# First stage by thirds of the columns: a new order on VectorE, TensorE and the loads

## The chip, the cores and the metric

The kernel runs on the 8 cores of one Trainium2 chip. Each core runs the same program on its own share of the tokens and exchanges nothing with the others. A time is device microseconds (us) of the slowest core; a profile is one execution, taken on the slowest core, and its times count from the first instruction.

## What is computed

One layer of an encoder: a modulated RMS norm, an input projection shared by a state-space group and an attention group, an output projection, a gated convolutional feed-forward network, a final norm. The change is in the first three lines of this cut, which make the input of the projection:

```python
mod = silu(c) @ w_ada + b_ada            # 6 sections, one vector per stream (prompt, sample)
sh_m, sc_m, g_m, sh_f, sc_f, g_f = split(mod, 6)
h = x * rsqrt(mean(x * x) + eps) * norm_mix_w * (1 + sc_m) + sh_m
z, xbc, dt, q, k, v = split(h @ w_in)
...                                      # conv, state-space scan, differential attention
x = x + g_m * (concat(y_ssd, y_att) @ w_out)
x = x + g_f * conv_ffn(rmsnorm(x) * norm_ffn_w * (1 + sc_f) + sh_f)
y = rmsnorm(x) * final_norm_w
```

## The kernel before

Features lie on the 128 partitions, tokens in the columns. x is eight tiles of 128 features (`XT`, k = 0 to 7) by T = 1044 columns: 1024 prompt tokens in eight slots, 4 in between, 16 of the sample. A bank of TensorE's accumulator takes a third, TG = 348 columns, so all projections go by three groups of 348.

The large products are exact to float32 by splitting: an operand a is rounded to a narrower a_hi, and a_lo = a - a_hi. One step of a product is then three passes over 348 columns (`chunk`, L512 to L518): hi by hi, hi by lo, lo by hi. A weight unit (128 output features by all 1024 inputs) is rounded on ScalarE (`w_hi`, L1461); its rest `weights_lo` is made on GpSimd (L1722), that of unit 1 on VectorE (L1123). The same is done to the modulated x: `h_hi` on ScalarE (L1492), `h_lo` on VectorE (`mod_lo`, L1105).

The first stage makes h while units 0 and 1 are already being multiplied, tile by tile. For tile k:

- TensorE multiplies silu(c) by chunk k of w_ada (`ada_products`, L546), VectorE copies the rows out (`ada_row`, L1075), TensorE adds and turns them (`ada_sum`, L578), VectorE adds the bias (`ada_out`, L1081) and makes the scale (L1099). The last two are `mods(k)`; a drain then raises mod_ready.
- VectorE multiplies the tile by the reciprocal root of the mean square (`x_norm`, L1069). That root comes once, from squares of all eight tiles summed on TensorE by a product with ones (L536) and a logarithm and an exponential on ScalarE (L1465, L1466).
- ScalarE scales and shifts the tile (L1489, two pieces with different vectors) and rounds it (L1492).
- VectorE subtracts (L1105). TensorE then runs the nine passes of unit 0 and the nine of unit 1 (`first_unit`).

Every engine runs its own list of instructions in the written order, and a wait holds all that stands behind it. Before the change, VectorE's list for tile k is x_norm(k), ada_row(k), mod_lo(k-1), mods(k); TensorE's is ada_products(k+2), unit 0 of tile k, ada_sum(k+2), unit 1 of tile k; ScalarE's is modulation and rounding of tile k, with the rounding of unit 1 ahead of tile 1 and that of unit 2 ahead of tile 6. `fill(n)` issues n products whose results nobody reads (L529).

All loads of the stage go through SyncE's queue in the order of L446 to L472: the condition, x in four pieces of two tiles with all constants after the second, unit 0, the feature columns (`COL`: norm weights, biases, convolution weights), chunks 0 and 1 of w_ada, unit 1, chunks 2 and 3, five small setup loads, chunks 4 to 7, the state h0, unit 2 and so on. Chunks 6 and 7 reuse the buffers of 0 and 1 and wait for their products. The wait `setup_in` (VectorE's `setup_rows` after tile 7's mods, and the bias product of tile 6 on TensorE, L611) counts the setup loads.

After the stage TensorE goes on with unit 2 and the rest of the projection, for which tile by tile waits no longer exist.

Of the kernel before, what the change touches and what calls it, by code (L numbers as in the profile page):

```python
# [126 lines left out]
def build():  # L127
# [172 lines left out]
    with ctx:  # L300
# [116 lines left out]
        def _(sp):  # L417
# [28 lines left out]
            sp.dma_start(CIN[:, :, :], a["c_t"]).then_inc(sem("cond_in"), 16)  # L446
            for i in range(4):
                sp.dma_start(XT[:, 2 * i:2 * i + 2, :], a["x_t"][:, 2 * i:2 * i + 2, :]).then_inc(sem(f"x_in{i}"), 16)
                if i == 1:
                    sp.dma_start(CONST[:, :], const_dram[:, :]).then_inc(sem("cond_in"), 16)  # L450
# [16 lines left out]
            for c in range(4, NFIRST):  # L467
                ada_in(c)
            setup(H0T[:, :], a["h0_t"])
            unit_in(2)  # L470
# [1428 lines left out]
```

## Time and profile before

| | us |
|---|---|
| median of 3 runs | 498.49 (498.06 to 499.08) |
| the profiled execution | 497.71 |
| its span, slowest core (others from 491.7) | 496.2 |
| TensorE busy, of the span | 462.6 (93%) |
| VectorE busy | 227.6 (46%) |
| ScalarE busy | 179.2 (36%) |
| GpSimd busy | 56.9 (11%) |
| TensorE's share of the chain that ended last | 78% |

The span runs from the first to the last instruction of that core; the profiled execution's own time has 1.5 us around it. Busy time of TensorE counts pipelined matmuls to their modelled ends, so 93% does not mean that the array is used at 93% of its peak. The chain that ended last is followed back from the last instruction to whatever released it; its shares say which engine held the end, stage by stage.

### The profile page before, as it was taken

What the parts mean: (1) busy time and instruction counts of PE and PEld (TensorE: products, weight loads), DVE (VectorE), ACT (ScalarE), POOL (GpSimd) and SP (SyncE); (2) the same over time, 40 slices, a digit from 0 to 9 for tenths busy, and PEclk for the clock granted to TensorE, in tenths of its full rate; (3) what the DMA queues carried; (4) which work ended last, traced back from release to release, by engine and by line L of the source; (5) the groups of instructions that cost most, each with busy time, mean ns of one, the idle gap of its engine ahead of it and who ended that gap; (6) DMA issues with size and microseconds to landing.
All of it is one profiled execution on the core that took longest, in us unless ns stands there. A gap on an engine that the chain in (4) does not pass through costs nothing.

```text
span 496.2 us, 9545 instructions; the slowest of 8 cores (491.7 to 496.2 us)
## 1 busy us (share of the span) xinstructions
PE 462.6 (93%) x3349; PEld 403.2 (81%) x3349; DVE 227.6 (46%) x525; ACT 179.2 (36%) x444; POOL 56.9 (11%) x41
## 2 busy tenths in 40 slices
PE   0799989999989999999999999999999999999992
PEld 0467778988878888898887656689999999999992
DVE  1457759754441111231230278734577777761211
ACT  2664553342124121302312235442365565551000
POOL 0020212202001011222335211000000000000000
PEclk9999999999989999999999999999999999999997
DMA  7999510676595636270344201988999988883003
GB/s 196 326 324 314 183 41 1 171 198 190 144 274 174 209 126 185 84 244 1 127 128 137 68 1 50 286 291 258 331 346 341 316 280 259 260 253 127 1 1 50
DMA packets 26031, 90.54 MB, mean 182 GB/s; under 512 B 3324, under 2 KB 6352, under 8 KB 24192
## 3 DMA queue, kind: packets, MB, share of 16 engines
q1 hardware_dynamic: 24960, 88.38, 56.7%
q0 software_dynamic: 480, 1.24, 0.7%
q10 hardware_dynamic: 544, 0.30, 0.5%
q8 instruction: 28, 0.46, 0.4%
q14 instruction: 19, 0.16, 0.1%
HBM read 88.06 MB, written 1.85 MB: 181 GB/s over the span
## 4 chain that ended last, share of the span: by engine, by line
PE 78%; DVE 6%; DMA 5%; ACT 5%; issue 4%; SPq 1%; DVEq 0%; ACTq 0%
PE PS L522 34%; PE PS L516 7%; PE PS L517 6%; PE PS L518 6%; DMA x_T<-x_t 4%; PE PS L554 3%; PE PS L819 3%; PE PS L820 3%; PE PS L821 3%; ACT x_T L1489 2%; PE PS L510 2%; PE PS L856 2%; ACT h_hi L1492 2%; DMA w_ada_late<-w_ada 1%; PE PS L693 1%
## 5 line engine op out<-in xcount | busy, mean ns | idle before, releaser
L522 PE MATMUL PS<-ffn_in,tail_weights 128*128 128x150 f32 x704 | 90.4, 290 | 0.0
L522 PEld LDWEIGHTS PS<-ffn_in,tail_weights 128*128 128x128 f32 x704 | 90.2, 189 | 0.0
L516 PE MATMUL PS<-h_hi,weights_hi 128*128 128x348 f32 x240 | 81.4, 339 | 1.0 <-DVE h_lo L1105 1.0
L517 PE MATMUL PS<-h_lo,weights_hi 128*128 128x348 f32 x240 | 77.8, 324 | 0.0
L518 PE MATMUL PS<-h_hi,weights_lo 128*128 128x348 f32 x240 | 77.6, 324 | 0.0
L1722 POOL TENSOR_TENSOR weights_lo<-weights_raw,weights_hi 128x1024 fp32r<-128x1024 f32 x17 | 42.9, 2524 | 208.3 <-ACT weights_hi L1461 208.2
L516 PEld LDWEIGHTS PS<-h_hi,weights_hi 128*128 128x128 f32 x240 | 45.6, 190 | 11.9 <-issue 11.8
L517 PEld LDWEIGHTS PS<-h_lo,weights_hi 128*128 128x128 f32 x240 | 45.7, 191 | 0.0
L518 PEld LDWEIGHTS PS<-h_hi,weights_lo 128*128 128x128 f32 x240 | 45.7, 190 | 0.0
L522 PE MATMUL PS<-g_T,tail_weights 128*128 128x148 f32 x352 | 44.5, 289 | 0.0
L522 PEld LDWEIGHTS PS<-g_T,tail_weights 128*128 128x128 f32 x352 | 44.4, 190 | 0.0
L1153 DVE SCALAR_TENSOR_TENSOR conv_acc<-conv_in,feature_cols,conv_acc 128x1044 f32<-128x1044 f32 x18 | 29.3, 1629 | 1.9
L1461 ACT ACTIVATE weights_hi<-weights_raw 128x1024 fp32r<-128x1024 f32 x18 | 19.0, 1054 | 29.4 <-PE PS L821 16.1
L819 PE MATMUL PS<-weights_hi,h_hi 128*128 128x512 f32 x64 | 26.3, 411 | 0.0
L820 PE MATMUL PS<-weights_lo,h_hi 128*128 128x512 f32 x64 | 25.2, 394 | 0.0
L821 PE MATMUL PS<-weights_hi,h_lo 128*128 128x512 f32 x64 | 25.2, 394 | 0.0
L536 PE MATMUL PS<-x_squares,CONST 128*128 128x348 f32 x24 | 10.0, 574 | 16.1 <-DMA CONST<-shape_constants 14.9
L1507 ACT ACTIVATE k_T<-PS 128x348 f32<-128x348 f32 x12 | 5.5, 461 | 49.5 <-PE PS L518 49.4
L522 PEld LDWEIGHTS PS<-h_own,weights_raw 128*128 128x128 f32 x160 | 20.9, 189 | 2.9 <-issue 2.9
L522 PE MATMUL PS<-h_own,weights_raw 128*128 128x150 f32 (+1 forms) x160 | 22.8, 296 | 0.0
L1670 ACT ACTIVATE full_squares<-x_own_T 128x150 f32<-128x150 f32 (+1 forms) x16 | 5.2, 328 | 48.1 <-DVE x_own_T L1440 37.0
L536 PEld LDWEIGHTS PS<-x_squares,CONST 128*128 128x128 f32 x24 | 5.5, 242 | 19.3 <-issue 18.3
(285 smaller groups left out, 668.0 us busy)
## 6 DMA issues: line engine op xcount, KB each, us to landing
tail_weights<-weights SPq DMA_DIRECT2D x74, 512.0 KB, 8.9
w_ada_late<-w_ada SPq DMA_DIRECT2D x32, 512.0 KB, 5.1
weights_raw<-weights SPq DMA_DIRECT2D x28, 512.0 KB, 6.8
w_ada<-w_ada SPq DMA_DIRECT2D x8, 1024.0 KB, 22.7
x_T<-x_t SPq DMA_DIRECT2D x4, 1044.0 KB, 13.0
k_cache_T<-k_cache_t SPq DMA_DIRECT2D x1, 1024.0 KB, 7.5
v_cache_rows<-v_cache SPq DMA_DIRECT2D x1, 1024.0 KB, 12.0
x_own_T<-x_t SPq DMA_DIRECT2D x1, 600.0 KB, 14.8
```

The lines of the kernel that those rows point to most:

```text
L516: pe.matmul(out, wh[:, ws], hi, start=start, stop=False)
L517: pe.matmul(out, wh[:, ws], lo, start=False, stop=False)
L518: return pe.matmul(out, wl[:, ws], hi, start=False, stop=stop)
L522: return pe.matmul(out, raw_slot(n)[:, i * P:(i + 1) * P], v, start=start, stop=stop)
L536: mm = pe.matmul(PS[:, g, 0:TG], C("ones"), SQ[2 * (j % 2)][:, g * TG:(g + 1) * TG], start=(j == 0), stop=(j == 3))
L554: mm = pe.matmul(PS[32 * j:32 * j + 32, 6, 256 * e:256 * (e + 1)], CT[:, 4 * h + j, COND0 - 2 * c:COND0 - 2 * c + 32], LA[i % 3][:, j, :], ...
L819: pe.matmul(out, h, wh[:, ws], start=(k == 0), stop=False)
L820: pe.matmul(out, h, wl[:, ws], start=False, stop=False)
L821: mm = pe.matmul(out, l, wh[:, ws], start=False, stop=(k == KT - 1))
L1153: step(ve, ve.scalar_tensor_tensor(out=A, in0=X[:, t:t + T], scalar=COL[:, w0 + t:w0 + t + 1], in1=A, op0=ALU.mult, op1=ALU.add), "dve_ste ...
L1461: mark(ac.activation(w_slot(n)[0][:, :], raw_slot(n)[:, :], ACT.Copy), "w_hi")
L1722: mark(gp.tensor_tensor(wl[:, :], raw_slot(n)[:, :], wh[:, :].bitcast(F32), ALU.subtract), "w_lo")
```

## The change

The list of the stage is reordered on four engines, and most of its instructions are cut into three thirds of 348 columns:

- Loads: only the constants that the stage reads (eps, cond_sum, ones, ident; 273 of the columns) come early, after x tiles 0 and 1; x tiles 6 and 7 come in three loads of 348 columns each; chunk 0 of w_ada and the first 73 feature columns come ahead of unit 0; all w_ada chunks come ahead of the setup loads, to which the rest of the constants and of the feature columns are added (NSETUP 6 to 8).
- Squares of tiles 6 and 7, the sum's last passes, the reciprocal root, x_norm of tile 0, modulation, rounding and subtraction of every tile: by thirds, each with its own semaphore count. TensorE waits per third.
- VectorE: for tiles 3 to 7 the order is ada_row(k), x_norm(k), mods(k), mod_lo(k-1). For tiles 0 to 2 it is written out. weights_lo of unit 0 moves from GpSimd to VectorE; for units 0 and 1 the slice of 128 columns for tile 0 is made first, the other 896 later.
- TensorE: eight fills before the first ada products; unit 0 of tile k now stands ahead of ada_products(k+2), and ada_sum(k+2) follows the first third of unit 1.

The diff, cut to its core (the merged semaphores of the mask and the cache loads, and the renamed waits, are left out):

```diff
+    c = {**{k: c[k] for k in EARLY}, **c}
+EARLY = ("eps", "cond_sum", "ones", "ident")
...
-                e.wait_ge(sem("w_lo"), SPLIT_AT[n] + 1)
+                e.wait_ge(sem("w_lo"), SPLIT_AT[n] + 3)
...
+            for i in range(3):
+                sp.dma_start(XT[:, 2 * i:2 * i + 2, :], a["x_t"][:, 2 * i:2 * i + 2, :]).then_inc(sem(f"x_in{i}"), 16)
+                if i == 0:
+                    sp.dma_start(CONST[:, 0:CONST_CUT], const_dram[:, 0:CONST_CUT]).then_inc(sem("cond_in"), 16)
+            for g in range(3):
+                cols = slice(g * TG, (g + 1) * TG)
+                sp.dma_start(XT[:, 6:8, cols], a["x_t"][:, 6:8, cols]).then_inc(sem(X_PIECE[g]), 16)
+
+            ada_in(0)
+            sp.dma_start(COL[:, 0:COL_CUT], a["cols"][:, 0:COL_CUT]).then_inc(sem("cols_in"), 16)
             unit_in(0)
-            sp.dma_start(COL[:, :], a["cols"]).then_inc(sem("cols_in"), 16)
-            ada_in(0)
             ada_in(1)
             unit_in(1)
-            for c in range(2, 4):
+            for c in range(2, NFIRST):
                 ada_in(c)
             setup(ONEHOT[:, :], onehot_dram[:, :])
             setup(RELB[:, :], a["rel_bias"])
             setup(LQK[:, :, :], a["lambdas"].unsqueeze(0).to_broadcast([P, 4, DK]))
             setup(HB[:, 0:3, :], a["heads"].unsqueeze(0).to_broadcast([P, 3, HS]))
             setup(WDT[:, :, :], a["w_dt"])
-            for c in range(4, NFIRST):
-                ada_in(c)
+            setup(CONST[:, CONST_CUT:], const_dram[:, CONST_CUT:])
+            setup(COL[:, COL_CUT:], a["cols"][:, COL_CUT:])
             setup(H0T[:, :], a["h0_t"])
...
+            def first_unit(n, k, summed=None):
+
+                if k == 0 and n == 1:
+                    pe.wait_ge(sem("w_lo"), 2)
+                elif k == 1:
                     weights_ready(pe, n)
                 for g in range(3):
+                    if n == 0:
+                        pe.wait_ge(sem("mod_lo"), 3 * k + g + 1)
+                    if n == 0 and k == 0:
+                        pe.wait_ge(sem("w_lo"), 1)
                     cols = slice(g * TG, (g + 1) * TG)
                     mm = chunk(PS[:, BANK[3 * n + g], 0:TG], n, k, HH[:, k, cols], HL[:, k, cols], k == 0, k == KT - 1)
                     if k == KT - 1:
                         mark(mm, "proj")
+                    if g == 0 and summed is not None:
+                        ada_sum(summed)
 
             pe.wait_ge(sem("cond_silu"), 1)
-            for c in range(2):
-                ada_products(c)
-                fill(2)
-                ada_sum(c)
-                fill(5 - c)
-            for k in range(KT):
+            fill(8)
+            ada_products(0)
+            fill(2)
+            ada_sum(0)
+            fill(5)
+            ada_products(1)
+            first_unit(0, 0, 1)
+            ada_products(2)
+            first_unit(1, 0)
+            first_unit(0, 1, 2)
+            ada_products(3)
+            first_unit(1, 1, 3)
+            for k in range(2, KT):
+                first_unit(0, k)
                 if k + 2 < NFIRST:
                     ada_products(k + 2)
-                if k == 0:
-                    fill(2)
-                first_unit(0, k)
-                if k + 2 < NFIRST:
-                    ada_sum(k + 2)
                 elif k + 2 == NFIRST:
 
                     pe.wait_ge(sem("ada_out"), NFIRST)
                     pe.wait_ge(sem("setup_in"), 16 * NSETUP)
                     mark(pe.matmul(PS[0:NH, 7, 128:512], RELB[:, :], ONEHOT[:, :], start=True, stop=True), "bias_vec")
-                first_unit(1, k)
+                first_unit(1, k, k + 2 if k + 2 < NFIRST else None)
...
+            def mod_lo(k, g0=0, g1=3):
+                for g in range(g0, g1):
+                    cols = slice(g * TG, (g + 1) * TG)
+                    ve.wait_ge(sem("mod_hi"), 3 * k + g + 1)
+                    mark(ve.tensor_tensor(HL[:, k, cols], XT[:, k, cols], HH[:, k, cols].bitcast(F32), ALU.subtract), "mod_lo")
+
+            def first_w_lo(n, c0, c1):
+                ve.wait_ge(sem("w_hi"), n + 1)
+                mark(ve.tensor_tensor(WLs[n][:, c0:c1], WRAW[n][:, c0:c1], WHs[n][:, c0:c1].bitcast(F32), ALU.subtract), "w_lo")
 
             def mods(c):
                 ada_out(c)
                 scale(AM, 1, "norm_mix", c, c + 1)
                 ve.drain().then_inc(sem("mod_ready"), 1)
 
+            for g in range(3):
+                cols = slice(g * TG, (g + 1) * TG)
+                ve.wait_ge(sem("x_sd"), g + 1)
+                mark(ve.tensor_tensor(XT[:, 0, cols], XT[:, 0, cols], RST[:, cols], ALU.mult), "x_normed")
             ve.wait_ge(sem("cols_in"), 16)
             ada_row(0)
+            first_w_lo(0, 0, P)
             mods(0)
-            ve.wait_ge(sem("x_sd"), 1)
-            x_norm(0)
+            x_norm(1)
+            mod_lo(0, 0, 1)
             ada_row(1)
-            x_norm(1)
+            mod_lo(0, 1, 2)
             mods(1)
-            mod_lo(0)
-            ve.wait_ge(sem("w_hi"), 2)
-            ve.wait_ge(sem("w_lo"), 1)
-            mark(ve.tensor_tensor(WLs[1][:, :], WRAW[1][:, :], WHs[1][:, :].bitcast(F32), ALU.subtract), "w_lo")
-            for k in range(2, NFIRST):
+            mod_lo(0, 2, 3)
+            first_w_lo(1, 0, P)
+            x_norm(2)
+            first_w_lo(0, P, D)
+            mod_lo(1, 0, 1)
+            ada_row(2)
+            mod_lo(1, 1, 2)
+            mods(2)
+            mod_lo(1, 2, 3)
+            first_w_lo(1, P, D)
+            for k in range(3, NFIRST):
+                ada_row(k)
                 x_norm(k)
-                ada_row(k)
+                mods(k)
                 mod_lo(k - 1)
-                mods(k)
             setup_rows()
...
+            for g in range(3):
+                cols = slice(g * TG, (g + 1) * TG)
+                ac.wait_ge(sem(X_PIECE[g]), 16)
+                ac.wait_ge(sem("sq_used"), 2)
+                mark(ac.activation(SQ[2][:, cols], XT[:, KT - 2, cols], ACT.Square), "sq")
+            for g in range(3):
+                ac.wait_ge(sem("sq_used"), 4 + g)
+                rstd(RST[:, g * TG:(g + 1) * TG], PS[:, g, 0:TG], D, "x_sd")
             w_hi(0)
-            ac.wait_ge(sem("sq_used"), 4)
-            rstd(RST[:, :].rearrange("p (g n) -> p g n", g=3), PS[:, 0:3, 0:TG], D, "x_sd")
             for k in range(KT):
                 if k == 1:
                     w_hi(1)
                 if k == 6:
                     w_hi(2)
                 ac.wait_ge(sem("mod_ready"), k + 1)
-                ac.wait_ge(sem("x_normed"), k + 1)
-                for c0, c1, c in ((0, SEQ + GAP, 0), (SEQ + GAP, T, 1)):
+
+                def mod_x(c0, c1, c):
                     mark(ac.activation(XT[:, k, c0:c1], XT[:, k, c0:c1], ACT.Identity, bias=MOD[:, 0, k, c:c + 1],
                                        scale=AM[:, k, c:c + 1]), "mod_x")
-                ac.wait_ge(sem("mod_x"), 2 * (k + 1))
-                mark(ac.activation(HH[:, k, :], XT[:, k, :], ACT.Copy), "mod_hi")
+
+                def mod_hi(g, done):
+                    ac.wait_ge(sem("mod_x"), 4 * k + done)
+                    mark(ac.activation(HH[:, k, g * TG:(g + 1) * TG], XT[:, k, g * TG:(g + 1) * TG], ACT.Copy), "mod_hi")
+
+                ac.wait_ge(sem("x_normed"), norm_at(k, 0))
+                mod_x(0, TG, 0)
+                ac.wait_ge(sem("x_normed"), norm_at(k, 1))
+                mod_x(TG, 2 * TG, 0)
+                mod_hi(0, 1)
+                ac.wait_ge(sem("x_normed"), norm_at(k, 2))
+                mod_x(2 * TG, SEQ + GAP, 0)
+                mod_x(SEQ + GAP, T, 1)
+                mod_hi(1, 2)
+                mod_hi(2, 4)
...
-            w_lo(0)
-            gp.wait_ge(sem("w_lo"), 2)
+            gp.wait_ge(sem("w_lo"), 4)
```

## Rows read from the trace of the kernel before

**Rows 1.** Busy time by stretch: first stage, one tile. start:end, length, busy (count), granted clock, DMA.

```profile
36.17:72.36 36.19, 33.48 (x251) 27.57 (x251) 24.31 (x41) 20.37 (x26) 3.19 (x2) 1.00 0.55 189
40.54:45.03 4.49, 4.49 (x39) 3.69 (x39) 3.00 (x6) 2.46 (x4) 0.00 (x0) 1.00 0.97 334
```

**Rows 2.** Chain that ended last, in order of time: start, us, what, line.

```profile
4.03 18.27 DMA x_T<-x_t
...
44.10 0.17 DVE mod_cols L1081
44.35 0.17 DVE scale_mix L1099
...
44.77 1.54 ACT x_T L1489 x2
46.40 1.09 ACT h_hi L1492
47.58 0.55 DVE h_lo L1105
...
48.74 0.17 DVE mod_cols L1081
...
68.06 1.26 DVE h_lo L1105
69.46 0.39 PE PS L516
```

**Rows 3.** TensorE in order of time: start, us, line, operation, shapes, [idle before].

```profile
14.94 6.06 PE L536 MATMUL PS<-x_squares,CONST 128*128 128x348 f32 x12 [14.94 <-DMA CONST<-shape_constants]
...
25.27 1.99 PE L536 MATMUL PS<-x_squares,CONST 128*128 128x348 f32 x6 [0.45 <-DVE x_squares L1056]
...
27.20 1.07 PE L546 MATMUL PS<-w_ada,cond_silu_T 128*32 128x256 f32 x16
...
29.41 1.36 PE L529 MATMUL PS<-CONST 128*128 128x128 f32 x10
...
43.43 0.40 PE L516 MATMUL PS<-h_hi,weights_hi 128*128 128x348 f32 x1
...
45.03 1.07 PE L546 MATMUL PS<-w_ada,cond_silu_T 128*32 128x256 f32 x16
...
66.42 0.80 PE L611 MATMUL PS<-bucket_of_distance,rel_bias_rows 32*4 32x384 f32 x2
```

**Rows 4.** VectorE in order of time.

```profile
12.22 1.25 DVE L1056 TENSOR_TENSOR x_squares<-x_squares,x_squares 128x1044 f32<-128x1044 f32 x1 [9.09 <-ACT x_squares L1472]
...
29.66 0.16 DVE L1081 TENSOR_TENSOR mod_cols<-PS,feature_cols 128x4 f32<-128x4 f32 x1 [0.83 <-PE PS L578]
...
31.91 0.42 DVE L1075 COPY mod_rows<-PS 128x256 f32<-128x256 f32 x1 [0.31 <-PE PS L546]
32.25 1.24 DVE L1069 TENSOR_TENSOR x_T<-x_T,x_rstd 128x1044 f32<-128x1044 f32 x1
...
46.31 0.42 DVE L1075 COPY mod_rows<-PS 128x256 f32<-128x256 f32 x1 [0.35 <-PE PS L546]
...
49.35 1.25 DVE L1069 TENSOR_TENSOR x_T<-x_T,x_rstd 128x1044 f32<-128x1044 f32 x1 [0.19 <-DVE scale_mix L1099]
...
65.27 0.23 DVE L1060 TENSOR_TENSOR lambda_vectors<-lambda_vectors 128x64 f32<-128x64 f32 x1 [0.26 <-DVE scale_mix L1099]
```

**Rows 5.** ScalarE in order of time.

```profile
31.69 1.53 ACT L1489 ACTIVATE x_T<-x_T,mod_cols,scale_mix 128x1028 f32<-128x1028 f32 x2 [2.03 <-DVE x_T L1069]
...
56.66 1.05 ACT L1461 ACTIVATE weights_hi<-weights_raw 128x1024 fp32r<-128x1024 f32 x1
...
72.52 1.15 ACT L1503 ACTIVATE conv_in<-PS 128x348 f32<-128x348 f32 x3
```

**Rows 6.** GpSimd and VectorE around 58 us, in order of time.

```profile
57.85 2.50 POOL L1722 TENSOR_TENSOR weights_lo<-weights_raw,weights_hi 128x1024 fp32r<-128x1024 f32 x1 [30.51 <-ACT weights_hi L1461]
...
58.28 2.09 DVE L1099 SCALAR_TENSOR_TENSOR scale_mix<-mod_cols,feature_cols 128x2 f32<-128x2 f32 x1
```

More of the change, by code:

```diff
@@ L410, in build, with norm_at @@
         OUT_BANK = [0, 1, 2, 3, 6, 0, 1, 2]
-        NSETUP = 6
+        NSETUP = 8
+        X_PIECE = ("x_in3", "x_in4_or_mask", "x_in5_or_caches")
+        def norm_at(k, g):
+            return g + 1 if k == 0 else 3 + k
         block = ctx.enter_context(nc.Block())
@@ L444, in late_in @@
                 sp.dma_start(LA[i % 3][:, :, :], piece.rearrange("p (k n) -> p k n", k=4)).then_inc(sem(f"ada_in{i % 3}"), 16)
[L446 to L450, printed above, removed]
             def setup(dst, src):
                 sp.dma_start(dst, src).then_inc(sem("setup_in"), 16)
+            sp.dma_start(CIN[:, :, :], a["c_t"]).then_inc(sem("cond_in"), 16)
+            for i in range(3):
[7 more added lines that the diff above has]
+            sp.dma_start(COL[:, 0:COL_CUT], a["cols"][:, 0:COL_CUT]).then_inc(sem("cols_in"), 16)
             unit_in(0)
-            sp.dma_start(COL[:, :], a["cols"]).then_inc(sem("cols_in"), 16)
-            ada_in(0)
             ada_in(1)
             unit_in(1)
-            for c in range(2, 4):
+            for c in range(2, NFIRST):
                 ada_in(c)
@@ L1045, in _ @@
             ch(ve.memset(YZ[:, :, :], 0.0))
-            for j in range(4):
+            for j in range(3):
                 A, B = SQ[2 * (j % 2)], SQ[2 * (j % 2) + 1]
-                if j == 3:
-                    ve.wait_ge(sem("x_in3"), 16)
-                    ve.wait_ge(sem("sq_used"), 2)
-                    step(ve, ve.tensor_tensor(B[:, :], XT[:, KT - 1, :], XT[:, KT - 1, :], ALU.mult), "dve_step")
-                    ve.wait_ge(sem("sq"), KT - 1)
-                else:
-                    ve.wait_ge(sem("sq"), 2 * j + 2)
-                mark(ve.tensor_tensor(A[:, :], A[:, :], B[:, :], ALU.add), "sq_pair")
+                ve.wait_ge(sem("sq"), 2 * j + 2)
+                mark(ve.tensor_tensor(A[:, :], A[:, :], B[:, :], ALU.add), "sq_pair")
+            for g in range(3):
+                cols = slice(g * TG, (g + 1) * TG)
+                ve.wait_ge(sem(X_PIECE[g]), 16)
+                ve.wait_ge(sem("sq_used"), 2)
+                step(ve, ve.tensor_tensor(SQ[3][:, cols], XT[:, KT - 1, cols], XT[:, KT - 1, cols], ALU.mult), "dve_step")
+                ve.wait_ge(sem("sq"), KT - 1 + g)
+                mark(ve.tensor_tensor(SQ[2][:, cols], SQ[2][:, cols], SQ[3][:, cols], ALU.add), "sq_pair")
             def setup_rows():
@@ L1295, in _ @@
             ve.wait_ge(sem("bias_turned"), 1)
-            ve.wait_ge(sem("mask_in"), 16)
+            ve.wait_ge(sem(X_PIECE[1]), 32)
             for p in range(2):
@@ L1466, in rstd @@
                 mark(ac.activation(out, out, ACT.Exp, scale=-0.5), name)
-            for k in range(KT - 1):
+            for k in range(KT - 2):
                 ac.wait_ge(sem(f"x_in{k // 2}"), 16)
@@ L1477, in _ @@
                     mark(ac.activation(STAT[:, 31:32], C("eps"), ACT.Ln), "act_step")
+            for g in range(3):
+                cols = slice(g * TG, (g + 1) * TG)
+                ac.wait_ge(sem(X_PIECE[g]), 16)
+                ac.wait_ge(sem("sq_used"), 2)
+                mark(ac.activation(SQ[2][:, cols], XT[:, KT - 2, cols], ACT.Square), "sq")
+            for g in range(3):
+                ac.wait_ge(sem("sq_used"), 4 + g)
+                rstd(RST[:, g * TG:(g + 1) * TG], PS[:, g, 0:TG], D, "x_sd")
             w_hi(0)
-            ac.wait_ge(sem("sq_used"), 4)
-            rstd(RST[:, :].rearrange("p (g n) -> p g n", g=3), PS[:, 0:3, 0:TG], D, "x_sd")
             for k in range(KT):
```

23 lines of the change are left out of this document (11 added, 12 removed).

## The prediction, made before the changed kernel was run

> **What bounds the kernel now.** I read the shares of the chain of waits first: TensorE holds most of it, so the question is whether the first stage is TensorE's too. The busy time by stretch says almost: from the first pass of unit 0 to the first pass of unit 2, TensorE is busy 33.48 of 36.19 us, and without a gap in the 4.49 us of one tile [rows 1]. The chain in order of time shows what paces a tile all the same [rows 2]: bias add (44.10), scale (44.35), modulation on ScalarE (44.77), rounding to h_hi (46.40), subtraction to h_lo (47.58), next bias add (48.74). Sum: 0.25 + 0.42 + 1.63 + 1.18 + 1.16 = 4.64 us. So two loops are nearly level: 4.64 us for the chain over VectorE and ScalarE, 4.49 us for TensorE's own work. Breaking the first can at best uncover the second. After the stage TensorE has work without a wait for VectorE, so I carry a shift of the stage's end one to one to the end of the kernel.
>
> I call the end of tile k's last subtraction t(k).
>
> **Part 1, the new loop.** VectorE's order for tile k is now: copy of the w_ada rows (ada_row(k)), x_norm(k), bias and scale (mods(k)), and only then the subtractions of tile k-1. On TensorE, ada_products(k+2) has gone from before first_unit(0, k) to behind it. These two moves meet. After the subtractions of tile k-1 VectorE's next instruction is ada_row(k+1), which waits for ada_products(k+1), which stands in TensorE's queue behind first_unit(0, k-1), which waits for the subtractions just made. Before, ada_products ran ahead of these passes and x_norm stood ahead of the copy, so the copy's wait was covered. Now x_norm, mods and the next subtractions all queue behind the waiting copy. The loop, step by step from t(k-1):
> - Three subtractions of 348 columns. A 1044-column one takes 1.25 us and lets the next start after 1.16 [rows 2]; a 64-column one takes 0.23 [rows 4]. Linear between these: 0.52 us, the next 0.435 later, 1.39 for three. Bounds: 1.25 (a third of the long one each) and 1.95 (a fixed 0.23 more each).
> - TensorE starts 0.15 us after a subtraction ends (68.06 + 1.26 to 69.46) [rows 2]. The first third is ready at t - 0.87, TensorE starts at t - 0.72, and nine passes with the changeover to the ada products take 1.60 (43.43 to 45.03) [rows 3]: the products start at t + 0.88.
> - From their start to ada_row on VectorE: 1.28 (45.03 to 46.31) [rows 3, 4].
> - ada_row to x_norm 0.34 (31.91 to 32.25); x_norm to mods 1.16; mods to the next instruction 0.61 (48.74 to 49.35) [rows 2, 4]. The sum on TensorE for mods stands behind the first third of unit 1 and needs ada_row only, so it is ready during x_norm.
> - The next three subtractions 1.39.
>
> Sum: 0.88 + 1.28 + 0.34 + 1.16 + 0.61 + 1.39 = 5.66 us for a tile, 1.0 more than now. With the subtraction's bounds 5.5 to 6.2. ScalarE doesn't decide: its tile takes 1.63 + 1.09 undivided [rows 2]; three 348-column copies take 1.15 [rows 5], hardly more than one whole, and the modulation grows by the fixed part of two more instructions, so about 3.1 us (2.7 to 3.8), all of it inside 5.66. TensorE then idles about 1.5 us in each loop.
>
> t(0) to t(1) comes to the same by another way: products at t + 0.79, 1.0 for them, 1.5 for unit 1's nine passes, 0.5 for the first third of unit 0, 0.05 + 0.69 through the sum to the bias add, 0.61, 0.52: 5.66 again. The small slices of weights_lo for units 0 and 1 (about 0.3 us each) and their remainders (about 1.1) lie on VectorE inside these waits: nothing, and 1 us if that cover were gone.
>
> **Part 2, the start up to t(0).** The sums of squares can begin with the first pair, added by 12.22 + 1.25 = 13.5 [rows 4], instead of with the constants, for which TensorE waited until 14.94 [rows 3]: 1.4 us. The x columns follow: by the last one's landing (4.03 + 18.27 = 22.3) [rows 2] 4.75 MB have come, and 0.43 MB of constants now come behind them, 2.0 us at that mean rate. By thirds, two passes of the sum (0.66) follow the last add instead of six (1.99), 1.3 less, and VectorE's four more instructions take back 0.6: the sum ends at 27.26 - 1.4 - 1.3 + 0.6 = 25.2. But eight fills follow, 16 instructions at about 0.12 (ten took 1.36): ada_products(0) starts near 27.1, now 27.20 [rows 3]. From there to the bias add 2.46 (to 29.66) [rows 4]: 29.5. What is gained is x_norm(0), which now stands behind mods(0) and will be done by then: modulation starts at 29.5 + 0.25 + 0.42 = 30.2 instead of 31.69 [rows 5]. Two thirds of it and a rounding (0.5, 0.5, 0.45) bring the first subtraction to 31.8, TensorE's first third to 32.5, the sum for tile 1 to 33.0, mods(1) to 33.65 to 34.25, and tile 0's last third, which stands behind mods(1), to t(0) = 34.8. Bounds 33.5 (no wait for mods(1)) and 36.5 (x or w_ada landing as late as now, x in shorter runs of memory).
>
> **Part 3, GpSimd.** weights_lo for unit 2 stays on GpSimd behind ScalarE's tile 5. Now it runs from 57.85 to 60.35 and the tiny scale of tile 6 takes 2.09 us, ending with it [rows 6]. In the new order ScalarE starts tile 5 at t(4) - 1.33, is done 3.1 later, weights_hi until GpSimd's start takes 1.19 (56.66 to 57.85) [rows 5, 6]: GpSimd runs from t(4) + 3.0 to + 5.5. The scale of tile 6 is due at 0.88 + 1.28 + 0.34 + 1.16 + 0.25 = t(4) + 3.9. It waits to 5.5: 1.5 us lost (0 to 2.2). By these rows only an instruction that begins beside GpSimd's is held, and I count x_norm, begun before it, as free. The Trainium skill (GPSIMD Engine Reference, Key points) counts VectorE instructions with two SBUF inputs as contending too, which x_norm is: by that both would stretch and the loss would be nearer the 2.2 and the sum 4.6.
>
> **Part 4, the end.** After t(6): products' place taken by the bias matmul at + 0.88, 0.8 us [rows 3], unit 1's nine passes 1.45, then tile 7's eighteen 2.85: + 6.0. VectorE's setup and tile 7's thirds end near + 3.4 to + 4.2, ahead of the passes that need them. Now the eighteen passes all follow the undivided subtraction: 69.46 + 2.85 = 72.3.
>
> **Moved at no cost.** Constants, most of the feature columns and the small setup loads go behind all w_ada chunks on SP's queue; their first readers besides the eight-fold setup wait come near t(6). Chunks 6 and 7 still wait for ada_products 0 and 1, both at about their old times. The reloads for units 3 to 5 wait for weights_lo some us longer; unit 3 is rounded only after the stage. If this cover fails it shows as a wait on setup_in at tile 6.
>
> **Sum.** 34.8 + 6 x 5.66 + 1.5 + 6.0 = 76.2 against 72.3: + 3.9 us. The profiled execution took 497.71 with a span of 496.2: 501.6. The median of the runs shown is 498.49, 0.78 above it: 502.4. Its own range: loops (5.5 to 6.0) give - 1 to + 2, the start - 1.3 to + 1.7, GpSimd - 1.5 to + 0.7; not all at once: 499.8 to 505.5.
>
> **Rivals.**
> - *TensorE sets the pace* (faster). If VectorE finds ada_row's products ready, a tile costs 4.49 us [rows 1]. All work from t(0) on then runs without a gap: 33.5 of the present stretch, less two thirds of a unit (0.9), plus chunk 2 (1.0): 34.9 + 33.6 = 68.5, - 3.8 us: 494.7. For it: TensorE idles only 2.7 us in the stretch and every subtraction third releases passes sooner. Against it: the loop of part 1 runs through three in-order queues. It decides from a loop under 4.5 us.
> - *A wash*: thirds cheap, no clash with GpSimd, t(0) at 33.5: 3.9 - 1 - 1.5 - 1.3, about nothing: 498.5.
> - *The clock falls* (slower still). Every stretch of this stage shows a granted clock of 1.00, the 2.4 GHz level [rows 1]; yet the first twelve passes of the sums, after 14.94 us of idling, took 6.06 us and six later ones 1.99 [rows 3], 0.51 each for 0.33. With TensorE idle over a quarter of each tile at half pace, 1.6 + 1.0 more in the loop: 6 x 2.6 = 15 us: 518. The Trainium skill (TensorE: Matmul & The Clock Gate, HAM oscillation) tells of just such a kernel whose waits in each tile drop the clock each time; the trace before has no such drop, hence a small chance.
>
> **Chances.** Forecast 0.72, clock 0.04, wash 0.10, TensorE's pace 0.14. A time within 0.2% (1 us) counts as no change, what this measurement can tell. Of the wash 0.07 is the same, 0.02 slower, 0.01 faster; 0.01 of the forecast is the same: faster 0.15, same 0.08, slower 0.77. The range 497.0 to 505.5 leaves out TensorE's pace and the clock.
>
> **What would show it.** ada_row waiting for TensorE about 2 us in each of tiles 3 to 7; subtractions of one tile 5.6 us behind those of the last; TensorE busy below three quarters in a tile; the weights_lo for unit 2 over a stretched scale; first passes near 32.5 and unit 2 starting near 76. Wrong if tiles follow at 4.5 us, if the copy doesn't wait, or if unit 2 starts before 72.

## The result: slower by 8 us, twice the forecast loss

The changed kernel took 506.74 us (506.22 to 507.48) against 498.66 for the kernel before in the same runs: ratio 1.0164 [1.0145, 1.0183], + 8.1 us where + 3.9 was forecast. The time lies outside the range given; the direction was right, the size was not. The medians of some experiments below hold disturbed runs that the ratios leave out, so the ratios are given.

Spans by core are 499.2 to 504.8 us (before: 491.7 to 496.2). The time was lost in the first stage and nowhere else that these runs show: the product for dt (L635 before, L663 after), the first work behind unit 2, starts at 75.2 to 76.6 us before, mean of the eight cores 75.91, and at 82.1 to 84.2 after, mean 83.27. That is + 7.4 of the + 8.1; the remaining 420 us differ by some us from core to core in both kernels.

VectorE of the changed kernel in order of time (start, us, engine, line, operation, shapes, [idle before <- what ended it]), core 4, the slowest, two tiles and the stall behind them:

```profile
49.89 0.42 DVE L1104 COPY mod_rows<-PS 128x256 f32<-128x256 f32 x1 [2.14 <-PE PS L564]
50.23 1.24 DVE L1098 TENSOR_TENSOR x_T<-x_T,x_rstd 128x1044 f32<-128x1044 f32 x1
51.39 0.15 DVE L1110 TENSOR_TENSOR mod_cols<-PS,feature_cols 128x4 f32<-128x4 f32 x1
...
52.07 1.39 DVE L1136 TENSOR_TENSOR h_lo<-x_T,h_hi 128x348 fp32r<-128x348 f32 x3 [0.26 <-DVE scale_mix L1128]
55.62 0.42 DVE L1104 COPY mod_rows<-PS 128x256 f32<-128x256 f32 x1 [2.16 <-PE PS L564]
...
57.79 1.38 DVE L1136 TENSOR_TENSOR h_lo<-x_T,h_hi 128x348 fp32r<-128x348 f32 x3 [0.26 <-DVE scale_mix L1128]
...
61.67 1.24 DVE L1098 TENSOR_TENSOR x_T<-x_T,x_rstd 128x1044 f32<-128x1044 f32 x1
62.83 0.15 DVE L1110 TENSOR_TENSOR mod_cols<-PS,feature_cols 128x4 f32<-128x4 f32 x1
63.09 2.06 DVE L1128 SCALAR_TENSOR_TENSOR scale_mix<-mod_cols,feature_cols 128x2 f32<-128x2 f32 x1
65.40 1.39 DVE L1136 TENSOR_TENSOR h_lo<-x_T,h_hi 128x348 fp32r<-128x348 f32 x3 [0.26 <-DVE scale_mix L1128]
70.47 0.42 DVE L1104 COPY mod_rows<-PS 128x256 f32<-128x256 f32 x1 [3.69 <-PE PS L564]
```

In [rows 4] the copy of the ada rows waited 0.35 us and the subtractions of a tile came every 4.64 us [rows 2]. Now the copy waits 2.14 to 2.16 for TensorE in each tile and the subtractions come every 5.7 (52.07, 57.79). The last wait, 3.69, is another thing, and TensorE's rows show it (same core; the passes of one third are left out):

```profile
32.47 0.40 PE L530 MATMUL PS<-h_hi,weights_hi 128*128 128x348 f32 x1 [1.08 <-DVE h_lo L1136]
...
35.11 0.40 PE L530 MATMUL PS<-h_hi,weights_hi 128*128 128x348 f32 x1 [0.70 <-DVE weights_lo L1140]
...
36.00 1.94 PE L564 MATMUL PS<-w_ada,cond_silu_T 128*32 128x256 f32 x16
...
52.74 0.40 PE L530 MATMUL PS<-h_hi,weights_hi 128*128 128x348 f32 x1 [0.64 <-DVE h_lo L1136]
54.34 1.07 PE L564 MATMUL PS<-w_ada,cond_silu_T 128*32 128x256 f32 x16
...
66.07 0.60 PE L530 MATMUL PS<-h_hi,weights_hi 128*128 128x348 f32 x1 [2.53 <-DVE h_lo L1136]
...
68.92 1.34 PE L564 MATMUL PS<-w_ada,cond_silu_T 128*32 128x256 f32 x16
...
80.10 0.32 PE L530 MATMUL PS<-h_hi,weights_hi 128*128 128x348 f32 x1
```

The sixteen ada products take 1.07 us in an ordinary tile, as in [rows 3], 1.94 at 36.00 and 1.34 at 68.92. The granted clock by stretch says why (core 4; start:end, length, busy (count) of TensorE's matmuls and weight loads, VectorE, ScalarE, GpSimd, then the granted clock, DMA):

```profile
34.85:42.10 7.25, 6.29 (x38) 4.39 (x38) 4.47 (x11) 3.23 (x8) 0.00 (x0) 0.76 0.97 332
42.10:63.10 21.00, 18.52 (x145) 13.54 (x146) 12.27 (x27) 13.44 (x29) 0.97 (x1) 1.00 0.70 210
...
66.10:70.00 3.90, 3.90 (x25) 2.96 (x25) 0.69 (x2) 2.54 (x6) 0.00 (x0) 0.56 0.40 139
```

The mean is 0.76 after the first waits and 0.56, nearly all at the lower level of 1.2 GHz, after the wait of 2.53 us; between them, over the plain loop with 0.64 us of waiting in each tile, it is 1.00. The first drop is on cores 0, 1, 2, 4 and 5, the second on all eight. Cut at the ends of the tiles' last subtractions, t(k), core 4 reads:

| piece | forecast | measured | what the difference is |
|---|---|---|---|
| t(0) | 34.8 | 34.85 | |
| t(0) to t(1) | 5.66 | 7.27 | clock 0.76; 5.71 on cores 3, 6, 7 where it stayed at 1.00 |
| t(1) to t(4), a tile | 5.66 | 5.63, 5.71, 5.71 | |
| t(4) to t(5) | 7.16 (with 1.5 for GpSimd) | 7.62 | the scale is held 1.9 longer than its 0.16 |
| t(5) to t(6) | 5.66 | 7.25 | clock 0.56 |
| t(6) to unit 2 | 6.0 | 6.06 | |
| unit 2's first pass | 76.2 | 80.10 | + 3.1 (clock, against 5.71 twice), + 0.5 (GpSimd), + 0.3 (the rest) |

### The profile page after: what moved, and what is told of

Read it like the earlier page. It is cut to its first block, busy times and chain, and to the rows that moved or that the text cites. A ratio compares the mean times of both kernels' runs of the same rounds, so it can differ in the third digit from the quotient of the medians.

```text
span 504.8 us, 9692 instructions; the slowest of 8 cores (499.2 to 504.8 us)
## 1 busy us (share of the span) xinstructions
PE 466.0 (92%) x3349; PEld 403.1 (80%) x3349; DVE 230.6 (46%) x550; ACT 185.4 (37%) x482; POOL 54.6 (11%) x40
## 3 DMA queue, kind: packets, MB, share of 16 engines
q0 software_dynamic: 480, 1.24, 0.7%
## 4 chain that ended last, share of the span: by engine, by line
PE 82%; DVE 6%; DMA 5%; issue 3%; ACT 1%; SPq 1%; DVEq 0%; ACTq 0%
PE PS L536 33%; PE PS L530 8%; PE PS L531 7%; PE PS L532 7%; PE PS L572 3%; PE PS L847 3%; PE PS L848 3%; PE PS L849 3%; DMA x_T<-x_t 3%; DMA w_ada_late<-w_ada 2%; PE PS L564 2%; PE PS L524 2%; PE PS L884 2%; PE PS L721 1%; DVE x_T L1098 1%
## 5 line engine op out<-in xcount | busy, mean ns | idle before, releaser
L530 PE MATMUL PS<-h_hi,weights_hi 128*128 128x348 f32 x240 | 82.1, 342 | 7.9 <-DVE h_lo L1136 7.0
L531 PE MATMUL PS<-h_lo,weights_hi 128*128 128x348 f32 x240 | 77.9, 325 | 0.0
L1787 POOL TENSOR_TENSOR weights_lo<-weights_raw,weights_hi 128x1024 fp32r<-128x1024 f32 x16 | 40.5, 2534 | 213.9 <-ACT weights_hi L1507 213.9
L1541 ACT ACTIVATE x_T<-x_T,mod_cols,scale_mix 128x348 f32<-128x348 f32 (+2 forms) x32 | 17.6, 596 | 19.8 <-DVEq L1145 19.8
```

What stands on the lines that cost most here:

```text
L530: pe.matmul(out, wh[:, ws], hi, start=start, stop=False)
L531: pe.matmul(out, wh[:, ws], lo, start=False, stop=False)
L1541: mark(ac.activation(XT[:, k, c0:c1], XT[:, k, c0:c1], ACT.Identity, bias=MOD[:, 0, k, c:c + 1], scale=AM[:, k, c:c + 1]), "mod_x")
L1787: mark(gp.tensor_tensor(wl[:, :], raw_slot(n)[:, :], wh[:, :].bitcast(F32), ALU.subtract), "w_lo")
```

## The experiments

The theory after the result: three separate losses, the loop (over 1 us a tile), GpSimd's hold (1.9 us) and two drops of the clock (about 1.5 us each, each behind a wait). "Step" is the plain time from one tile's first subtraction to the next between tiles 2 and 5, steps lengthened by GpSimd or by a clock drop left out; "dt" is the mean start of the dt product over the cores, lowest to highest.

| run | step, us | dt starts | ratio to before [interval] |
|---|---|---|---|
| before | 4.64 | 75.9 (75.2 to 76.6) | |
| after | 5.71 | 83.3 (82.1 to 84.2) | 1.0164 [1.0145, 1.0183] |
| e1_products_ahead | 4.53 | 76.2 (74.9 to 77.5) | 1.0013 [0.9994, 1.0032] |
| e2_norm_first | 5.48 | 81.2 (78.8 to 82.7) | 1.0122 [1.0082, 1.0162] |
| e3_lo2_on_vector | 5.71 | 79.8 (78.3 to 81.0) | 1.0095 [1.0061, 1.0129] |
| e4_fills | 5.72 | 80.9 (80.3 to 81.8) | 1.0111 [1.0078, 1.0144] |
| e5_old_products_behind | 5.32 | 78.8 (77.9 to 79.6) | 1.0059 [1.0031, 1.0088] |
| e6_old_modulation_ahead | 4.52 | 75.1 (74.1 to 78.8) | 0.9980 [0.9952, 1.0009] |
| e7_old_tensor_order | 4.86 | 77.3 (76.0 to 79.1) | 1.0020 [1.0005, 1.0035] |
| e8_both_whole_tiles | 6.44 | 87.4 (85.0 to 90.8) | 1.0244 [1.0226, 1.0261] |
| v1_combined | 4.53 | 74.1 (73.3 to 74.8) | 0.9954 [0.9927, 0.9981] |
| v2_early | 4.53 | 72.9 (71.6 to 75.9) | 0.9934 [0.9907, 0.9960] |
| v3_unit2_last | 4.52 | 71.9 (71.2 to 72.5) | 0.9907 [0.9878, 0.9935] |

The ratios follow the dt starts throughout, which supports carrying the stage's end one to one to the kernel's.

### The loop, from the changed kernel

e1_products_ahead puts the products back ahead of unit 0:

```diff
             for k in range(2, KT):
+                if k + 2 < NFIRST:
+                    ada_products(k + 2)
                 first_unit(0, k)
-                if k + 2 < NFIRST:
-                    ada_products(k + 2)
-                elif k + 2 == NFIRST:
+                if k + 2 == NFIRST:
```

> The changed kernel with one thing undone: for tiles 2 to 7 ada_products(k+2) stands again ahead of unit 0 of tile k on TensorE. Queue theory (the 5.71 us a tile is the loop subtraction, unit 0, ada products, copy, norm, bias, subtraction): the loop is cut, tiles 3 to 6 follow at TensorE's own 4.5 us, the copy no longer waits; 4 x 1.2 = 4.8 us less, and 1.5 more if the second clock drop (62 to 70 us) goes with the idling: 500.5 us (499 to 502.5). Rival, the fixed cost of three times as many small instructions on VectorE and ScalarE makes the tile long: steps stay at 5.7, time within 1 us of 506.7.

e2_norm_first swaps two calls on VectorE:

```diff
             for k in range(3, NFIRST):
-                ada_row(k)
                 x_norm(k)
+                ada_row(k)
                 mods(k)
```

> The changed kernel with x_norm(k) again ahead of the copy ada_row(k) on VectorE for tiles 3 to 7; TensorE's order as changed. Queue theory: x_norm now fills the copy's wait, but the sum for the bias then comes last, copy to sum to bias add 0.42 + 0.13 + 0.69 in place of 0.34 + 1.16: steps of 5.4 instead of 5.71, 1.3 us less in all: 505.4 us (504.4 to 506.2). Rival, only the copy's place matters and x_norm's 1.16 us is saved whole in each tile: steps of 4.6, 501.7 us.

VectorE of e1 in order of time, core 4:

```profile
52.49 0.42 DVE L1104 COPY mod_rows<-PS 128x256 f32<-128x256 f32 x1
...
54.85 0.16 DVE L1110 TENSOR_TENSOR mod_cols<-PS,feature_cols 128x4 f32<-128x4 f32 x1 [0.79 <-PE PS L596]
...
55.54 1.38 DVE L1136 TENSOR_TENSOR h_lo<-x_T,h_hi 128x348 fp32r<-128x348 f32 x3 [0.26 <-DVE scale_mix L1128]
...
60.07 3.56 DVE L1136 TENSOR_TENSOR h_lo<-x_T,h_hi 128x348 fp32r<-128x348 f32 x3 [0.26 <-DVE scale_mix L1128]
```

and of e2, core 4:

```profile
55.19 0.42 DVE L1104 COPY mod_rows<-PS 128x256 f32<-128x256 f32 x1 [1.00 <-PE PS L564]
56.45 0.16 DVE L1110 TENSOR_TENSOR mod_cols<-PS,feature_cols 128x4 f32<-128x4 f32 x1 [0.83 <-PE PS L596]
...
57.13 1.38 DVE L1136 TENSOR_TENSOR h_lo<-x_T,h_hi 128x348 fp32r<-128x348 f32 x3 [0.26 <-DVE scale_mix L1128]
```

In e1 the copy waits for nothing any more, the step is 4.53 (55.54 to 60.07), TensorE's own 4.49 of [rows 1], and the wait has moved to the bias add. One move of one call gave back 7 of the 8 us: the loop with its five tiles, and with it the second clock drop (granted clock 1.00 from 42 us on on every core). GpSimd still stretches the three subtractions of tile 5 to 3.56, but what they delay is partly covered. In e2 x_norm fills part of the wait; the bias add then waits 0.83 for the sum, so 1.24 us moved gain 0.23 a tile. Both times lie in the ranges expected.

### The loop, from the kernel before

Is it one move or the two together? Four kernels on whole tiles ask that. e5_old_products_behind moves the products on TensorE:

```diff
-                if k + 2 < NFIRST:
-                    ada_products(k + 2)
                 if k == 0:
+                    ada_products(k + 2)
                     fill(2)
                 first_unit(0, k)
+                if 0 < k and k + 2 < NFIRST:
+                    ada_products(k + 2)
                 if k + 2 < NFIRST:
                     ada_sum(k + 2)
```

> The kernel before with one part of the change alone: ada_products(k+2) behind unit 0 (from k = 1 on), with whole-tile modulation and VectorE's old order. Theory: the loop of 5.7 us a tile needs both moves (products behind unit 0, and unit 0 behind a modulation that stands behind ada_row on VectorE); TensorE's move alone makes ada_row late but the modulation of the tile is already done, so steps go from 4.64 to about 5.0 us and the time to 500.2 us (499.2 to 501.5). Rival: TensorE's move alone makes the loop: steps of 5.7 us and 504 to 505.5 us.

e6_old_modulation_ahead moves the subtraction on VectorE:

```diff
             for k in range(2, NFIRST):
-                x_norm(k)
                 ada_row(k)
-                mod_lo(k - 1)
+                x_norm(k)
                 mods(k)
+                mod_lo(k - 1)
```

> The kernel before with the other part of the change alone: VectorE's order is ada_row(k), x_norm(k), mods(k), and then the subtraction of tile k-1, whole tiles; TensorE's order is the old one (ada_products ahead of unit 0). Theory: without TensorE's move the copy finds its products ready, and tiles follow at TensorE's own 4.5 us in place of 4.64: 0 to 1 us off, 498.5 to 499.3 us. Rival: VectorE's move alone already makes the subtraction late (its part of the loop is 0.34 + 1.16 + 0.61 + 1.16 us behind the copy) and steps are 5 us or more: 501 us or above.

e5 missed: 5.32 us a tile, not 5.0. All engines of e5 in order of time, core 0, show a loop of its own:

```profile
53.41 0.42 DVE L1076 COPY mod_rows<-PS 128x256 f32<-128x256 f32 x1 [1.96 <-PE PS L546]
53.76 1.24 DVE L1106 TENSOR_TENSOR h_lo<-x_T,h_hi 128x1044 fp32r<-128x1044 f32 x1
53.98 0.58 PE L578 MATMUL PS<-CONST,mod_rows 128*128 128x2 f32 x4 [0.77 <-DVE mod_rows L1076]
```

The sum stood directly behind the products in TensorE's queue, so TensorE itself waited 0.77 us for the copy of what it had just made. The changed kernel has a third of unit 1 between them. So e5 did not settle the question, and e7_old_tensor_order was made: e5 with the sum behind unit 1's first third, as in the changed kernel.

```diff
+                    if g == 0 and summed is not None:
+                        ada_sum(summed)
...
-                if k + 2 < NFIRST:
-                    ada_sum(k + 2)
-                elif k + 2 == NFIRST:
+                if k + 2 == NFIRST:
...
-                first_unit(1, k)
+                first_unit(1, k, k + 2 if k + 2 < NFIRST else None)
```

> The kernel before, whole tiles, with the changed kernel's order on TensorE alone: unit 0 of tile k, then ada_products(k+2), then the first third of unit 1, then ada_sum(k+2) (from tile 1 on); VectorE's order stays x_norm, ada_row, subtraction of the last tile, mods. Unlike the run with the products behind unit 0 and their sum directly behind them, TensorE has passes between the two. Theory: this move alone makes no loop longer than the one before, as the subtraction stands in front of mods on VectorE: from one subtraction 1.39 to TensorE, 1.55 for nine passes, 1.27 to the copy, 0.34 to the next subtraction, 4.55 in all: steps of 4.6 to 4.8 us and 498.5 to 500.5 us. Rival: TensorE's move alone carries the loss (the 5.32 us per tile of the earlier run were the move itself and not the sum behind it): steps of 5.2 us or more and 502 us or above.

e8_both_whole_tiles has the edits of e7 and e6 together.

> The kernel before, whole tiles, with both moves of the loop: TensorE's order of the changed kernel and VectorE's order ada_row(k), x_norm(k), mods(k), subtraction of tile k-1 (from tile 3 on as there; here from tile 2 on). Theory: the loop now holds all of it, and without thirds more than in the changed kernel: copy to x_norm 0.34, 1.16, 0.61, the whole subtraction and TensorE's start 1.39, nine passes 1.55, products to copy 1.27: 6.3 us a tile (6.1 to 6.6) in place of 5.71, about 10 us over the kernel before, 509 us (506 to 513), and more if the clock falls. Rival: the loop of the changed kernel came from its thirds or its loads and not from the two moves: steps under 5.5 us and under 504 us.

VectorE of e7, core 7:

```profile
52.32 0.42 DVE L1076 COPY mod_rows<-PS 128x256 f32<-128x256 f32 x1 [1.51 <-PE PS L546]
52.66 1.24 DVE L1106 TENSOR_TENSOR h_lo<-x_T,h_hi 128x1044 fp32r<-128x1044 f32 x1
...
57.51 1.24 DVE L1106 TENSOR_TENSOR h_lo<-x_T,h_hi 128x1044 fp32r<-128x1044 f32 x1
```

and of e8, core 4:

```profile
45.87 1.25 DVE L1106 TENSOR_TENSOR h_lo<-x_T,h_hi 128x1044 fp32r<-128x1044 f32 x1 [0.26 <-DVE scale_mix L1100]
50.13 0.42 DVE L1076 COPY mod_rows<-PS 128x256 f32<-128x256 f32 x1 [3.02 <-PE PS L546]
...
52.31 1.25 DVE L1106 TENSOR_TENSOR h_lo<-x_T,h_hi 128x1044 fp32r<-128x1044 f32 x1 [0.26 <-DVE scale_mix L1100]
```

Neither move: 4.64. TensorE's alone: 4.86, a little over the 4.6 to 4.8 expected, where the copy waits 1.51 and yet the subtraction follows it at once, since mods stands behind. VectorE's alone: 4.52, TensorE's own pace. Both: 6.44, where the copy waits 3.02 and three more instructions queue behind it. 0.2 and - 0.1 apart, + 1.8 together: it is the meeting of the two moves that makes the loop, as the prediction had it. The changed kernel, with thirds, has 5.71. e8's steps shown here are those at the full clock: TensorE waits 1.36 us in each tile there, and behind such waits the clock fell on cores 0, 1, 4, 5 and 6 and not on 2, 3 and 7, which is part of the spread of its dt starts. The scatter of e6 (dt up to 78.8) is a load: its core 1 had TensorE wait for a chunk of w_ada, with the clock low behind the wait (the products took 1.51).

```profile
46.28 1.51 PE L546 MATMUL PS<-w_ada,cond_silu_T 128*32 128x256 f32 x16 [2.49 <-DMA w_ada<-w_ada]
```

### GpSimd and the clock

e3_lo2_on_vector makes the rest of unit 2's weights on VectorE:

```diff
                 mods(k)
                 mod_lo(k - 1)
+                if k == 6:
+                    first_w_lo(2, 0, D)
...
-            gp.wait_ge(sem("w_lo"), 4)
-            w_lo(2)
+            gp.wait_ge(sem("w_lo"), 5)
```

> The changed kernel with weights_lo of unit 2 made on VectorE (1.2 us, in its 2.1 us wait for the copy of tile 7) instead of on GpSimd. Theory: the 1.9 us by which the scale of tile 6 is stretched goes, and with it TensorE's 2.5 us of idling in one piece and the clock drop at 62 to 70 us (1.5 us): 503.3 us, granted clock 1.00 from 44 us on. Rival, the clock falls there because TensorE idles a quarter of every tile and would have fallen anyway: 504.8 us with a drop still in 55 to 75 us.

e4_fills covers TensorE's idle places with products that nobody reads:

```diff
             ada_products(1)
+            fill(4)
             first_unit(0, 0, 1)
...
+                    if n == 0 and k == 0 and g == 2:
+                        fill(3)
...
             for k in range(2, KT):
+                if k == 5:
+                    fill(9, 6, 256)
                 first_unit(0, k)
```

> The changed kernel with fills whose results nobody reads put where TensorE idles longest: 4 before unit 0 of tile 0, 3 before its last third, 9 before unit 0 of tile 5. All waits and orders stay. Theory, the clock falls because TensorE idles: granted 1.00 through the stage on all cores, steps of 5.7 from tile 0 to 1 and from 5 to 6 instead of 7.2, 3.0 us less: 503.7 us (503 to 505). Rival, the clock is lowered for another reason: two drops as before, 506.7 us or more.

The granted clock by stretch of e3, core 0:

```profile
66.10:70.00 3.90, 3.58 (x31) 2.27 (x29) 2.51 (x6) 1.43 (x5) 0.00 (x0) 1.00 0.40 134
```

of e4, core 1:

```profile
34.85:42.10 7.25, 6.34 (x57) 4.72 (x59) 5.53 (x11) 4.77 (x11) 0.00 (x0) 1.00 0.97 338
...
66.10:70.00 3.90, 3.53 (x31) 2.24 (x29) 2.09 (x5) 1.44 (x5) 0.00 (x0) 1.00 0.10 42
```

and VectorE of e4:

```profile
61.70 2.06 DVE L1133 SCALAR_TENSOR_TENSOR scale_mix<-mod_cols,feature_cols 128x2 f32<-128x2 f32 x1
```

e3 takes 3.5 us off the stage: the hold of 1.9 and the drop behind it, in one edit that knows nothing of the clock. e4 leaves loop and hold as they are (the scale still takes 2.06) and only keeps TensorE busy: the clock stays at 1.00 in every stretch on all eight cores and 2.4 us of the stage are back. That is less than the 3.0 expected, as the first drop had hit only five cores of the eight and the dt starts are a mean of all. So the drops followed from TensorE's waits.

### All together

v1_combined has the edits of e1 and e3 and the first two fills of e4.

> The changed kernel with the three repairs together: ada_products(k+2) ahead of unit 0 from tile 2 on, weights_lo for unit 2 on VectorE in place of GpSimd, and seven fills at TensorE's two early idle places (four ahead of unit 0 of tile 0, three ahead of its last third). If the three costs (loop 1.2 us a tile over five tiles, 1.9 us stall beside GpSimd, clock about 1.5 us at the start and as much behind the stall) are separate, they all go: steps of 4.5 to 4.7 us from tile to tile, granted clock 1.00 to 70 us on every core, unit 2's dt product starting near 74.5 us, and 497.2 us (496.2 to 498.2), a ratio near 0.997. Rival: the three overlap, because in e1's kernel TensorE is the bound and already hides the stall and the second clock drop; then only the early clock is left to win over e1 and the time is 498.5 to 499.2.

v2_early reorders the start too and leaves the three fills out; the last argument of `first_unit` names the products issued behind the sum (TensorE and VectorE, cut):

```diff
-            first_unit(0, 0, 1)
-            ada_products(2)
-            first_unit(1, 0)
-            first_unit(0, 1, 2)
+            first_unit(0, 0, 1, 2)
+            first_unit(1, 0, 2)
             ada_products(3)
+            first_unit(0, 1)
             first_unit(1, 1, 3)
...
-            x_norm(2)
+            ada_row(2)
             first_w_lo(0, P, D)
             mod_lo(1, 0, 1)
-            ada_row(2)
-            mod_lo(1, 1, 2)
-            mods(2)
-            mod_lo(1, 2, 3)
+            x_norm(2)
+            mod_lo(1, 1, 3)
             first_w_lo(1, P, D)
+            mods(2)
```

> v1's kernel with the start reordered as well: ada_products(2) directly behind ada_sum(1) after the first third of unit 0 of tile 0, ada_products(3) ahead of unit 0 of tile 1, and on VectorE ada_row(2) and x_norm(2) between the parts of mod_lo(1), so that already the steps from tile 0 to 1 and 1 to 2 are free of the wait of ada_row for TensorE. Two steps then cost 4.5 instead of 5.7 us: 2.4 us less than v1, 494.8 us (493.5 to 496.5). Rival: at the start it is VectorE's h_lo that is late and not the products, so that the products in front push back the first subtraction: within 0.7 us of v1.

v1's three repairs add up: 1.84 us off the stage of the kernel before, the clock at 1.00 on all cores. On six cores v2's dt product starts at 71.6 to 72.7, about 2 us earlier than in v1 and near the 2.4 expected, on two later (75.2 and 75.9); its interval overlaps v1's. ScalarE of v2 on core 5:

```profile
58.38 1.06 ACT L1510 ACTIVATE weights_hi<-weights_raw 128x1024 fp32r<-128x1024 f32 x1 [3.14 <-DMA weights_raw<-weights]
```

and the stretch behind it, same core:

```profile
62.00:66.00 4.00, 3.72 (x15) 3.20 (x13) 3.02 (x12) 3.73 (x9) 0.00 (x0) 0.57 0.36 131
```

The faster stage had run into a load: unit 2's weights hold ScalarE, TensorE idles 1.34 us and the clock falls. v3_unit2_last takes unit 2 out of the loop:

```diff
-                if k == 6:
+                if k == 7:
                     w_hi(2)
...
-                if k == 6:
-                    first_w_lo(2, 0, D)
             setup_rows()
             mod_lo(KT - 1)
+            first_w_lo(2, 0, D)
```

> v2's kernel with the rounding of unit 2's weights on ScalarE moved from tile 6 to tile 7 and their weights_lo on VectorE moved behind the last subtraction. In v2 the loads of unit 2's weights landed so late on cores 5 and 7 that ScalarE waited 3.1 us for them in tile 6, TensorE then idled 1.3 us and its granted clock fell to 0.57 and 0.75 of the next 4 us; the dt product started at 75.2 and 75.9 us there against 72.6 to 72.8 on the other six. Theory: with unit 2 off the loop every core starts it at 72.4 to 72.9 us, granted clock 1.00, and the slowest core ends 1 to 2.5 us below v2: 494.5 us (493 to 496). Rival: a rounding that comes later only moves the same DMA wait to the end of the stage, or the later weights_lo makes unit 2's first pass late: dt at 73.5 or more on all cores and no gain over v1.

Measured: a ratio of 0.9907, 494.0 us against the 498.66 of the kernel before, faster than both kernels, dt at 71.2 to 72.5 on all cores, granted clock 1.00. The 72.6 to 72.8 that its expectation gives for v2's six good cores were misread; the trace has 71.6 to 72.7. So v3 brings the two late cores to the pace of the six and leaves the six as they were. VectorE of v3, core 0:

```profile
51.94 1.38 DVE L1138 TENSOR_TENSOR h_lo<-x_T,h_hi 128x348 fp32r<-128x348 f32 x3 [0.26 <-DVE scale_mix L1130]
...
56.48 1.38 DVE L1138 TENSOR_TENSOR h_lo<-x_T,h_hi 128x348 fp32r<-128x348 f32 x3 [0.26 <-DVE scale_mix L1130]
```

4.54 us a tile, near the 4.49 that the rival "TensorE sets the pace" took for its 494.7: once the copy never waits, that rival's pace is reached. What the thirds give of this is not shown, as e6 keeps the same pace (4.52) with whole tiles, and v3 differs from it in the loads, the start and unit 2 as well.

## Why the prediction missed

**Part 1, the loop: held.** 5.66 forecast, 5.63 to 5.71 measured, with the wait of the copy as its sign, and e7, e6 and e8 show the mechanism. One sign beside it missed: TensorE was to be busy under three quarters of a tile and was at 88% (18.52 of 21.00). The row counts the passes to their modelled ends, so of the 1.2 us between 5.71 and TensorE's own 4.49 it shows little more than the 0.64 ahead of unit 0; a busy share was a poor sign for a loop.

**Part 2, the start: held as a total** (34.8 and 34.85; first subtraction 31.8 and 31.69).

**Part 3, GpSimd: mis-sized.** 1.5 was the value taken, 1.90 measured (2.06 less 0.16), within its bounds. The scale was due at t(4) + 3.9 and came then; GpSimd began at + 3.0, as worked out, but took 2.99 instead of 2.50:

```profile
62.13 2.99 POOL L1787 TENSOR_TENSOR weights_lo<-weights_raw,weights_hi 128x1024 fp32r<-128x1024 f32 x1 [60.76 <-ACT weights_hi L1507]
```

x_norm was running when it began (61.67 to 62.91) and kept its usual 1.24; in e2, where VectorE was waiting at that point, the same GpSimd instruction took 2.36 (core 4 of both):

```profile
61.47 2.36 POOL L1787 TENSOR_TENSOR weights_lo<-weights_raw,weights_hi 128x1024 fp32r<-128x1024 f32 x1 [60.10 <-ACT weights_hi L1507]
```

So x_norm, counted as free, was free itself, but GpSimd was held by it, and the scale by GpSimd. The Trainium skill (GPSIMD Engine Reference, Key points) names VectorE instructions with two SBUF inputs as contending; the trace agrees that x_norm is one, and shows that only the side that came second grew.

**Part 4, the end: held** (6.0 and 6.06). "Moved at no cost" held for the changed kernel: no wait on setup_in stands at tile 6.

**The step that failed: the clock.** It stood apart from the forecast, as a rival in which every tile falls to half pace, 15 us at a chance of 0.04, so that the forecast had no clock term at all. What happened is in between: the steady loop, with 0.64 us of waiting a tile, stayed at 1.00, and the forecast's own exceptions did not: the waits at the start of tile 0 (1.08 and 0.70) and the 2.53 behind GpSimd's hold. Against the 5.71 at full clock the drops cost 1.56 and 1.54 us on core 4 and make 3.1 of the 3.9 that the sum lacks; the second cost 1.4 to 2.2 over the eight cores. A row pointed there: the passes of [rows 3] ran slow behind one long idle time. A hold that was worked out at 1.5 us, atop the loop's wait, was the longest idle of the stage and the first place to ask what comes behind it. The Trainium skill (TensorE: Matmul & The Clock Gate, HAM oscillation) tells of a kernel whose wait in each tile, longer than the tile's own work, drops the clock every time. The waits here were 0.64 us of 5.71, and the row for 42.10 to 63.10 shows no drop: the likeness that the prediction drew did not hold for the plain loop.

## What to carry to other kernels

When an instruction that waits for another engine moves ahead of work that the other engine needs, follow the loop through both queues: two moves that are harmless alone can make a tile pay for the whole round trip. Price the clock where the new order leaves the tensor engine idle longest, not for all tiles or none and as a chance for each core, and count a stall there together with the slow passes behind it. A stage that gets faster meets the next load: look at what is issued last and used in the loop.

## What was not expected of the hardware

The same waits dropped the clock on some cores and not on others. Core 3 of the changed kernel has the idle times of core 4 at the start of tile 0, to 0.01 us, and kept the full clock there. TensorE in order of time:

```profile
32.10 0.40 PE L530 MATMUL PS<-h_hi,weights_hi 128*128 128x348 f32 x1 [1.08 <-DVE h_lo L1136]
...
34.73 0.40 PE L530 MATMUL PS<-h_hi,weights_hi 128*128 128x348 f32 x1 [0.70 <-DVE weights_lo L1140]
...
35.39 1.07 PE L564 MATMUL PS<-w_ada,cond_silu_T 128*32 128x256 f32 x16
```

the stretch on core 3:

```profile
34.85:42.10 7.25, 6.38 (x58) 4.51 (x59) 5.03 (x9) 4.79 (x12) 0.00 (x0) 1.00 1.00 350
```

Which cores fall differs from kernel to kernel (0, 1, 2, 4 and 5 here, 4 to 7 in e1). The Trainium skill (TensorE: Matmul & The Clock Gate, Part 1: The HAM clock gate) says that the number of slow passes varies between runs of one kernel; the trace agrees in that equal waits gave unequal clocks. What decides between the cores stays open; no run here tells it apart. Behind the 2.53 us all eight fell, but a long wait did not always bring a drop: in e2 TensorE waited 1.88 to 1.90 us at that place and cores 2, 3 and 7 kept the full clock; in e8 it waited 2.75 to 2.77 and cores 0, 2, 5 and 7 kept it. Two cores of e8 behind that wait, core 7 and then core 1:

```profile
66.00:70.00 4.00, 2.10 (x21) 1.75 (x25) 1.41 (x2) 2.61 (x3) 0.00 (x0) 1.00 0.33 119
70.00:74.00 4.00, 2.87 (x25) 1.93 (x17) 2.86 (x5) 1.06 (x1) 0.00 (x0) 1.00 0.00 0
...
66.00:70.00 4.00, 1.46 (x5) 1.49 (x6) 2.03 (x4) 2.61 (x3) 0.00 (x0) 0.66 0.35 131
70.00:74.00 4.00, 4.00 (x24) 2.35 (x23) 0.44 (x2) 0.00 (x0) 0.00 (x0) 0.50 0.00 0
```

And a GpSimd instruction and a VectorE instruction beside it do not share the loss in these rows: the one that began second took it (GpSimd's 2.99 behind x_norm, then the scale's 2.06 behind GpSimd).
